# Gathering an expert group's tokens already transposed, in place of gathering rows and turning them

**Profiler page.** How to read it: one execution, slowest core, us unless ns; L and a number is a source line. 1 busy time by engine, 2 the same in 40 slices (tenths; PEclk the granted TensorE clock), 3 DMA queues, 4 the chain that set the end, 5 groups by cost and what they waited for, 6 DMA issues and landing times.

```text
span 1904.9 us, 26750 instructions
## 1 busy us (share of the span) xinstructions
PE 1762.6 (93%) x9345; PEld 1461.5 (77%) x9345; DVE 1276.7 (67%) x2020; ACT 1083.5 (57%) x1673; POOL 13.8 (1%) x29
## 2 busy tenths in 40 slices
PE   5897789999998999999999899888999998889998
PEld 4785478788887866788888788577999776669997
DVE  5686657889886766689889753755454555555544
ACT  2443247978884354678878652546344554564433
POOL 1000000000000000000000000000000000000000
PEclk9998799999999999899999997799999998999999
DMA  9876638999994845399999753022655561216552
GB/s 349 302 252 227 216 121 292 333 367 355 328 373 151 313 126 184 118 366 350 337 371 351 242 177 111 23 89 85 189 181 186 169 212 54 89 45 190 186 183 82
DMA packets 217284, 413.07 MB, mean 217 GB/s; under 512 B 13120, under 2 KB 69488, under 8 KB 216800
## 3 DMA queue, kind: packets, MB, share of 16 engines
q1 hardware_dynamic: 214176, 400.74, 61.1%
q0 software_dynamic: 1904, 8.26, 1.3%
q10 hardware_dynamic: 1120, 2.97, 0.4%
HBM read 410.87 MB, written 1.05 MB: 216 GB/s over the span
## 4 chain that ended last, share of the span: by engine, by line
PE 75%; DVE 11%; ACT 6%; issue 3%; DMA 3%; DVEq 0%; ACTq 0%; SPq 0%
PE banks L737 20%; PE banks L738 20%; PE banks L739 20%; DVE weights_low L2111 3%; PE banks L1157 1%; DMA weight_ring<-in_ada_w 1%; DVE row_gains L2382 1%; PE banks L754 1%; PE banks L767 1%; ACT scratch L1699 1%; ACT weights_high L1840 1%; PE banks L890 1%; DVE x_state L2237 1%; ACT weights_high L1548 1%; PE banks L794 1%
## 5 line engine op out<-in xcount | busy, mean ns | idle before, releaser
L2111 DVE TENSOR_TENSOR weights_low<-weight_ring,weights_high 128x1024 fp32r<-128x1024 f32 (+1 forms) x656 | 771.2, 1217 | 189.0 <-ACT weights_high L1548 107.5
L737 PE MATMUL banks<-weights_high,features_parts 128*128 128x512 f32 (+1 forms) x1488 | 594.0, 399 | 20.5 <-DVE weights_low L2111 5.7
L738 PE MATMUL banks<-weights_low,features_parts 128*128 128x512 f32 (+1 forms) x1488 | 583.2, 392 | 0.0
L739 PE MATMUL banks<-weights_high,features_parts 128*128 128x512 f32 (+1 forms) x1488 | 582.8, 392 | 0.0
L1840 ACT ACTIVATE weights_high<-weight_ring 128x1024 fp32r<-128x1024 f32 x384 | 394.2, 1060 | 91.0 <-PE banks L739 53.6
L737 PEld LDWEIGHTS banks<-weights_high,features_parts 128*128 128x128 f32 x1488 | 282.6, 190 | 87.3 <-issue 26.0
L739 PEld LDWEIGHTS banks<-weights_high,features_parts 128*128 128x128 f32 x1488 | 282.2, 190 | 60.0
L738 PEld LDWEIGHTS banks<-weights_low,features_parts 128*128 128x128 f32 x1488 | 283.0, 190 | 55.6 <-issue 1.0
L1548 ACT ACTIVATE weights_high<-weight_ring 128x1024 fp32r<-128x1024 f32 (+1 forms) x176 | 176.0, 1043 | 139.8 <-PE banks L739 89.0
L737 PE MATMUL banks<-features_parts,weights_high 128*128 128x256 f32 x736 | 210.6, 286 | 1.7 <-DVE features_parts L2206 1.5
L738 PE MATMUL banks<-features_parts,weights_high 128*128 128x256 f32 x736 | 208.5, 283 | 0.0
(11 more groups left out here) (388 smaller groups left out, 1632.5 us busy)
## 6 DMA issues: line engine op xcount, KB each, us to landing
weight_ring<-in_exp_w_gate SPq DMA_DIRECT2D x128, 512.0 KB, 5.2
weight_ring<-in_exp_w_up SPq DMA_DIRECT2D x128, 512.0 KB, 5.2
weight_ring<-in_exp_w_down SPq DMA_DIRECT2D x128, 512.0 KB, 5.3
weight_ring<-in_ada_w SPq DMA_DIRECT2D x96, 512.0 KB, 5.6
weight_ring<-in_ffn_wg SPq DMA_DIRECT2D x44, 512.0 KB, 4.7
weight_ring<-in_ffn_wu SPq DMA_DIRECT2D x44, 512.0 KB, 4.8
weight_ring<-in_ffn_wd SPq DMA_DIRECT2D x44, 512.0 KB, 4.2
weight_ring<-in_even_w_in SPq DMA_DIRECT2D x28, 512.0 KB, 5.9
```

The source lines that it names most:

```text
L737: eng.matmul(dst, lh, rh, start=first, stop=False, **kw)
L738: eng.matmul(dst, lh, rl, start=False, stop=False, **kw)
L739: mm = eng.matmul(dst, ll, rh, start=False, stop=last, **kw)
L2111: V(half_of(low(s), i, size), half_of(slot(n), i, size), half_of(high(s), i, size).bitcast(F32), ALU.subtract)\
```

**Starting point.**

- time, median of 3 runs: 1906.68 us (1900.48 to 1910.45)
- the profiled execution: 1906.68 us, span 1904.9 us
- PE busy: 1762.6 us (93%), 9345 instructions
- PEld (weight loads) busy: 1461.5 us (77%)
- DVE busy: 1276.7 us (67%)
- ACT busy: 1083.5 us (57%)
- mean granted TensorE clock: 0.959
- chain that ended last: PE 75%, DVE 11%, ACT 6%, issue 3%, DMA 3%

**Reference program.**

```python
def grouped_moe(h, router_w, router_b, w_gate, w_up, w_down):
    t = h.reshape(B_ * S, D)                       # 256 x 1024
    scores = jax.nn.sigmoid((t @ router_w).astype(jnp.float32))
    sel = scores + router_b.astype(jnp.float32)
    ...                                            # best of 4 groups of 4 experts, its top 2 experts
    combine = jnp.einsum('nk,nke->ne', top_w, jax.nn.one_hot(top_idx, N_EXPERTS, dtype=jnp.float32))
    y = jnp.zeros((t.shape[0], D), jnp.float32)
    for e in range(N_EXPERTS):
        he = jax.nn.silu(t @ w_gate[e]) * (t @ w_up[e])
        y = y + combine[:, e:e + 1] * (he @ w_down[e]).astype(jnp.float32)
```

**Patch.** The gather takes the operands the other way round: blocks of 128 features of the tokens are the stationary operand and the one-hot matrix is the moving one, so that the result comes out as features x slots. Eight matmuls of 512 columns become 32 of 128 columns. The copy into SLOT_ROWS on ScalarE and the eight transposes on TensorE go away, and ScalarE's scaling of the blocks moves ahead of one weight split and of the last expert's hidden state.

```diff
--- before.py
+++ after.py
@@ -348,7 +348,6 @@
                  "used"]
         moe = {n: sem("moe_" + n) for n in NAMES[:-1]}
         moe["used"] = weights_used
-        rows_gathered, rows_taken = sem("slot_rows_gathered"), sem("slot_rows_taken")
         slots_chosen, gathered, backs_turned = sem("slots_chosen"), sem("tokens_gathered"), sem("backs_turned")
         xg_taken, xg_high, xg_split = sem("gathered_taken"), sem("gathered_high"), sem("gathered_split")
         backs_copied, keys_lowered = sem("backs_copied"), sem("keys_lowered")
@@ -373,7 +372,6 @@
         NL = [NBR[:, tb * D:(tb + 1) * D] for tb in range(TB)]
         CHOSEN = PRR[:, 4096:4352].rearrange("p (t n) -> p t n", t=TB)
         SEL = CHOSEN.bitcast(F32)
-        SLOT_ROWS = PR[:, 5640:6664]
         BACK = PRR[:, 4352:5632]
         WSL = PR[:, 5632:5636]
 
@@ -993,26 +991,19 @@
             def gather(G):
 
                 eng.wait_ge(slots_chosen, G + 1)
-                for h in range(2):
-                    at = slice(h * 512, (h + 1) * 512)
-                    for tb in range(TB):
-                        eng.matmul(B[4 + h][:, :], CHOSEN[:, tb, :], NH[tb][:, at], start=tb == 0, stop=False)
-                        mm = eng.matmul(B[4 + h][:, :], CHOSEN[:, tb, :], NL[tb][:, at], start=False, stop=tb == TB - 1)
-                    mm.then_inc(rows_gathered, 1)
+                for b in range(2):
+                    for k in range(4):
+                        at, dst = slice((4 * b + k) * 128, (4 * b + k + 1) * 128), B[4 + b][:, k * 128:(k + 1) * 128]
+                        for tb in range(TB):
+                            chosen = CHOSEN[:, tb, :]
+                            eng.matmul(dst, NH[tb][:, at], chosen, start=tb == 0, stop=False)
+                            mm = eng.matmul(dst, NL[tb][:, at], chosen, start=False, stop=tb == TB - 1)
+                    mm.then_inc(gathered, 1)
                 for tb in range(TB):
                     eng.transpose(B[3][:, tb * 128:(tb + 1) * 128], SEL[:, tb, :], ident)
                 for tb in range(TB):
                     mm = eng.matmul(B[3][:, 256:260], SEL[:, tb, :], CMB[:, tb, :], start=(tb == 0), stop=(tb == TB - 1))
                 mm.then_inc(backs_turned, 1)
-
-            def turn_rows(G):
-
-                for h in range(2):
-                    eng.wait_ge(rows_taken, G * 2 + (h + 1))
-                    for k in range(4):
-                        at = (4 * h + k) * 128
-                        mm = eng.transpose(B[4 + h][:, k * 128:(k + 1) * 128], SLOT_ROWS[:, at:at + 128], ident)
-                    mm.then_inc(gathered, 1)
 
             def experts_pass(m, P, G, wait_tile, exact):
 
@@ -1081,8 +1072,6 @@
                     gather(G + 1)
                 down(2, (0,))
                 turn_hidden(3)
-                if not exact:
-                    turn_rows(G + 1)
                 down(2, (1,))
                 down(3)
 
@@ -1125,7 +1114,6 @@
                 stay_busy(0, 8)
                 eng.wait_ge(rows_split, l + 1)
                 gather(5 * l)
-                turn_rows(5 * l)
                 stay_busy(0, 11)
                 eng.wait_ge(backs_copied, 5 * l + 1)
                 first_split = tiles[base]["split"]
@@ -1745,12 +1733,6 @@
                 eng.wait_ge(diff_squares, 2 * n)
                 take_root(VAR, 2 * n, 128)
 
-            def take_rows(G):
-
-                for h in range(2):
-                    eng.wait_ge(rows_gathered, G * 2 + (h + 1))
-                    eng.activation(SLOT_ROWS[:, h * 512:(h + 1) * 512], B[4 + h][:, :], ACT.Copy).then_inc(rows_taken, 1)
-
             def take_gathered(G, l, half):
 
                 eng.wait_ge(gathered, G * 2 + (half + 1))
@@ -1803,12 +1785,10 @@
                 take_hidden(2)
                 split_to(23)
                 if not exact:
-                    take_rows(G + 1)
+                    take_gathered(G + 1, l, 0)
+                    take_gathered(G + 1, l, 1)
                 split_to(24)
                 take_hidden(3)
-                if not exact:
-                    take_gathered(G + 1, l, 0)
-                    take_gathered(G + 1, l, 1)
                 split_to(25)
                 if not exact:
                     high_gathered(G + 1)
@@ -1826,7 +1806,6 @@
                 eng.activation(ST[:, 0:32], B[6][:, 0:32], ACT.Sigmoid).then_inc(*told.up())
                 first = tiles[st[f"moe{l}"]]
                 splits(first["split"] + SPLITS)
-                take_rows(5 * l)
                 for half in range(2):
                     take_gathered(5 * l, l, half)
                 high_gathered(5 * l)
```

**Effect.** The edit cost 0.55% of the run time.

| | before | after |
|---|---|---|
| time, median of 10 runs each | 1908.78 us (1900.48 to 1913.70) | 1917.11 us (1915.75 to 1923.29) |
| ratio, 95% interval | | 1.0055 (1.0038 to 1.0072) |
| the profiled execution, span | 1904.9 us | 1918.6 us |
| PE busy, instructions | 1762.6 us, 9345 | 1775.5 us, 9505 |
| ACT busy, instructions | 1083.5 us, 1673 | 1076.6 us, 1653 |

The kernel became slower by half a per cent. PE has 160 instructions more (ten gathers with 24 more matmuls and 8 fewer transposes each), ACT 20 copies fewer.

A forecast was written before the change was run, and what follows sets the result against it. The prediction took TensorE's pace to bound the expert loop: eight loop gathers add 13 us, the two layers' openings win 2 us, the transposes' time hardly returns, so +11 us gives 1917 us, between 1903 and 1943.

The forecast's parts named there:

- The price of a matmul: New gather: 32 matmuls of 128 columns at 0.11 us each, 3.5 us in all, 1.65 more than before.
- The transposes' time doesn't come back: Expert loop, before the last down product's second half: removing eight transposes (0.87 us) only makes TensorE wait longer.
- Eight passes at 1.65 us: Gathers in the expert loop: each of eight costs 1.65 us more, 13 us in all.
- The opening: Each layer's exposed opening gather: ScalarE scales the first half after 16 matmuls, without copy; 2 us won for both layers.
- The sum: Whole kernel: 13 us lost in the loop, 2 us won in the openings, together +11 us, 1917 us.
- The upper rival: Gather: a matmul costs 0.23 us whatever its width, gather 7.4 us, end near 1955 us; no separate chance (slower overall 0.52).

**Why the prediction was right about the time, and where its terms missed.**

**Main cause.** The kernel became slower because the new gather costs TensorE 1.66 us more per pass: 32 matmuls with a 128x128 weight load each start 0.11 us apart (3.53 us), where 8 matmuls of 512 columns started 0.23 us apart (1.87 us). The loop runs at TensorE's pace, so each of the six distances from gather to gather grew from 71.4 to 73.04 us. With only the loop's gathers changed, and the two opening gathers left as they were, the kernel took 1916.79 us against 1909.57 before (ratio 1.0037, 1.0023 to 1.0050).

**The price of a matmul: right, from a row that couldn't show it.** The prediction took 0.11 us from four 128x128 products with a weight load each (0.44 us) and held open 0.06 (columns) and 0.23 (width doesn't matter). The trace has 0.11. With 64 instead of 128 moving columns the distance stayed at 0.11 us and the gather at 3.49 us, so it isn't the columns. It isn't a fixed price of a matmul either: elsewhere in the trace after, 32 products whose weights have only 64 columns need 1.42 us for all their loads, under 0.05 us each. That leaves the load of 128 columns of weights. The row that the price came from has unrounded operands, though, and unrounded products go slower by their columns: 32 of 256 columns took 7.14 us in the kernel before, about 0.22 us each, where rounded ones have 0.23 us for 512 columns. By the columns alone 128 unrounded ones would come to an estimated 0.11 us as well. The row had two readings with the same number, and that the one which holds for the rounded gather was taken is partly luck. The two lines, before and then after:

```profile
26.77 7.14 PE L1157 MATMUL banks<-qk_features,aux 128*128 128x256 f32 x32 [0.62 <-ACT qk_features L1570]
```

```profile
1153.89 1.42 PEld L1365 LDWEIGHTS banks<-constants,projected 128*64 128x64 f32 x32
```

The Trainium skill, "TensorE: Matmul & The Clock Gate", section "LDWEIGHTS (loading the stationary operand)", puts a weight load at its columns divided by 1.2 in ns; 128 columns give an estimated 107 ns by that. The trace agrees: the gather's weight loads start 0.11 us apart, though each is recorded as 0.19 us long.

**The transposes' time doesn't come back: right.** The prediction said that they lie beside a chain with a fixed end: ScalarE's two splits, the last hidden state, its low part. From the first split to TensorE's restart that chain took 4.18 us before and 4.19 after, TensorE's wait at its end rose from 0.16 to 1.04 us, and with eight idle transposes put back in the place of the old ones the wait was 0.17 us, a pass 73.00 us and the time 1918.51 us (ratio 1.0041, 1.0027 to 1.0055), against the changed kernel's 1917.11. Two details were read wrongly. TensorE's wait before was 0.16 us; the 0.58 us that the prediction took for it is idle time of the weight loads, most of which the running matmul covers. And what ends last in the chain is VectorE, whose low parts of two splits (2.36 us) end 0.96 us after ScalarE is done with the hidden state, before as after the change.

**Eight passes at 1.65 us: too large.** The prediction charged the gather's extra time to every pass. Only three of a layer's four passes pay it. The last pays 0.8 us, because the scatter behind it waits for VectorE, and VectorE was ready sooner: ScalarE scales the gathered blocks earlier, and the wait for the result's low part fell from 1.29 to 0.42 us. A layer's loop loses 3 x 1.65 + 0.8 = 5.75 us, two layers 11.5 and not 13.

**The opening: too small.** The prediction gave it 1 us per layer, from the shorter chain, and put what the idle time does to TensorE's clock at nothing. The chain itself became 0.77 us shorter (7.80 instead of 8.57 us to the first product). But the profiles show 3.25 and 2.37 us per layer up to the second gather. Of the rest 1.6 us per layer is TensorE's clock: with the row copies and transposes the engine stood idle for 2.5 us ahead of the first product and then ran at half clock for some 3 us in three of four profiled openings; with the new gather it stood for 0.8 us and kept the full clock in all six profiled with 128 moving columns. That the shorter idle time is what kept the clock is read from these openings; no run changed it alone. From the first product to the second gather it was 57.60 us where the clock fell and 55.97 where it stayed up after the same idle time (the first layer before has 0.9 us more, 0.54 of it a wait for split weights). With only the opening changed the kernel took 1904.24 us against 1909.57 (ratio 0.9975, 0.9960 to 0.9989). The Trainium skill, "TensorE: Matmul & The Clock Gate", section "What's actually happening", describes this clock gate with two states, half and full. The trace agrees that the clock knows these two levels here. It also shows that the same idle time, 2.5 us, may or may not drop it.

**The sum.** The two misses have opposite signs, so the time was met (1917 forecast, 1917.11 measured) with a sum whose terms were off: the profiles have 11.5 - 5.6 = 5.9 us where the prediction had 13 - 2 = 11. The near hit is luck for another reason too: the 11 us were added to 1906.68, the median of three runs, while ten runs of the kernel before have 1908.78, so that the medians grew by 8.3. The upper rival, 1955 us for 0.23 us a matmul, isn't covered by its own terms: eight gathers of 5.5 us more give 1951.

**What stays open.** The ratio 1.0055 says 10.5 us (7.3 to 13.7), the medians say 8.3, and 7.5 against the 27 later runs of the kernel before (1909.57); the profiles show 5.9 us where the change acts. By medians the opening alone (-5.3) and the loop alone (+7.2) add up to +1.9 us, against +7.5 for both together, and +8.9 with the eight idle transposes put back. In the profiled stretch from opening gather to scatter the parts give -4.4 and +8.8, so +4.4, against +5.9 together, and what is left is of the size of single events there (one pass of 72.54 instead of 71.4 us with the opening alone, one opening whose clock stayed up with the loop alone). So most of the rest lies outside of it, where the work is the same and the granted clock differs between single executions. The two profiled ones (0.959 before, 0.955 after) overstate that: the mean granted clock is 0.956 over the 27 later runs before and 0.956 over 13 runs after. Why the changed kernel should be worse outside of the stretch was not found.

**What to carry to other kernels.**

Exchanging the operands to get a transposed result for free multiplies the weight loads: price it by the distance between starts of narrow matmuls in the trace (0.11 us each here), not by the columns, and compare it with what the transposes cost where they stand, which may be nothing beside a longer chain of other engines. A change that stands in several places should be costed in each of them: here it won 5 us where the chain was exposed (1904.24 us with the opening alone, 1909.57 before) and lost 7 in the loop (1916.79 us with the loop alone), and only the opening was worth changing. A row that lends its price to another kind of instruction must agree with it in what could set that price, the number format included.

**What the runs showed of the hardware that was not expected.**

With 64 moving columns instead of 128 (the other 64 slots left out), the same 32 matmuls at the same distances let TensorE's clock fall to half for a while behind the gather (granted 0.77 over 6 us, matmuls of 512 columns 0.43 us apart). It fell behind five of the eight gathers in the loop, which made passes of 74.6 instead of 73.0 us, and behind both opening gathers (granted 0.54 over 7.5 us); with 128 columns it fell behind none of 24 gathers in the loop, in the three kernels profiled with them. The kernel became slower, 1929.12 against 1917.11 us. PE showed as busy throughout (5.30 of 5.30 us from the gather on), so an idle stretch is not what came before the fall here: with the weight loads as the pace, fewer columns saved no time and cost some in the clock.
